# RWKV's last two side projections as split fp32r passes, one gate evacuated at another place, and the norms moved into the stages that use them

## The edit

The norm becomes a class whose parts run inside the blocks of RWKV and PEER, with readiness told by slices of the normed tensor. Side tiles f0 and f1 are rounded by ScalarE into a new tile `side_high` during the levels of the iteration before, and GpSimd writes their rests over the raw weights in the ring; TensorE then does three fp32r passes for each 128x128 block. The sigmoid that evacuates f3 is put ahead of the wait for the group norm's variance, with a square root of one column behind it. The last iteration gets a few more idle-time matmuls (`turn`).

```diff
+    class Norm:
+
+        VEC = 5
+
+        def __init__(self, tag, w, dst, buffers):
+            self.V, self.E, self.S, self.G = steps(tag + "_vec"), steps(tag + "_pe"), steps(tag + "_act"), steps(tag + "_pool")
+            self.w, self.dst = w, dst
+            self.sq, self.hw, self.rs, self.root = buffers
+            self.ss = banks[0][:, 0:T]
+
+        def scaled(self, engine, ks):
+            return engine.tensor_tensor(self.dst[:, ks], self.hw[:, ks], self.rs.unsqueeze(1).to_broadcast([P, ks.stop - ks.start, T]), ALU.mult)
+
+        def vector(self, v):
+            V, E, S, sq, rs = self.V, self.E, self.S, self.sq, self.rs
+            for k in range(0, KT // 2, 2):
+                v.tensor_tensor(sq[:, k:k + 2], h[:, k:k + 2], h[:, k:k + 2], ALU.mult).then_inc(V.sem, V.one(f"sq{k}"))
+            v.wait_ge(E.sem, E.at("ss"))
+            v.tensor_scalar(rs, self.ss, 1.0 / D, EPS, ALU.mult, ALU.add).then_inc(V.sem, V.one("ms"))
+            v.wait_ge(S.sem, S.at("root"))
+            v.reciprocal(rs, rs).then_inc(V.sem, V.one("rs"))
+            v.wait_ge(V.sem, V.now())
+            for a, b in ((0, 2), (2, self.VEC)):
+                self.scaled(v, slice(a, b)).then_inc(V.sem, V.one(f"x{a}"))
+
+        def tensor(self, te, idle):
+            V, E, S, sq = self.V, self.E, self.S, self.sq
+            turn(te, banks[1], 3)
+            for n, k in enumerate((0, 2, 4, 6)):
+                te.wait_ge(*((V.sem, V.at(f"sq{k}")) if k < KT // 2 else (S.sem, S.at(f"sq{k}"))))
+                for j in range(2):
+                    mm = te.matmul(self.ss, ones, sq[:, k + j, :], start=(n + j == 0), stop=(n + j == 4))
+            mm.then_inc(E.sem, E.one("ss"))
+            turn(te, banks[1], idle)
+
+        def scalar(self, a):
+            V, S, sq, hw, rs = self.V, self.S, self.sq, self.hw, self.rs
+            for k in range(KT // 2, KT, 2):
+                a.activation(sq[:, k:k + 2], h[:, k:k + 2], ACT.Square).then_inc(S.sem, S.one(f"sq{k}"))
+
+            def weighted(ks):
+                for k in ks:
+                    a.activation(hw[:, k], h[:, k], ACT.Copy, scale=self.w[:, k:k + 1]).then_inc(S.sem, S.one(f"hw{k}"))
+
+            a.activation(self.root, ones[:, 0:1], ACT.Sqrt).then_inc(S.sem, S.one())
+            weighted(range(self.VEC))
+            a.wait_ge(V.sem, V.at("ms"))
+            a.activation(rs, rs, ACT.Sqrt).then_inc(S.sem, S.one("root"))
+            weighted(range(self.VEC, KT))
+
+        def gpsimd(self, g):
+            g.wait_ge(self.S.sem, self.S.at(f"hw{KT - 1}"))
+            g.wait_ge(self.V.sem, self.V.at("rs"))
+            for a, b in ((self.VEC, self.VEC + 1), (self.VEC + 1, KT)):
+                self.scaled(g, slice(a, b)).then_inc(self.G.sem, self.G.one(f"x{a}"))
+
+        def ready(self, engine, k):
+            if k in (0, 2):
+                engine.wait_ge(self.V.sem, self.V.at(f"x{k}"))
+            if k in (self.VEC, self.VEC + 1):
+                engine.wait_ge(self.G.sem, self.G.at(f"x{k}"))
+
+        def all_ready(self, engine):
+            engine.wait_ge(self.V.sem, self.V.at("x2"))
+            engine.wait_ge(self.G.sem, self.G.at(f"x{self.VEC + 1}"))
+
...
+        norm = Norm("mixnorm", norm_w[:, 2 * l], xn, (zg[:, 0], zg[:, 1], zg[:, 2, 0], zg[:, 2, 1, 0:1]))
...
-                        if n < 2:
-                            te.wait_ge(loaded_f[n], 16 * i + 16)
...
                         if n < 2:
...
                         else:
                             te.wait_ge(*((VF.sem, VF.at("tap3", i)) if n == 2 else (SF.sem, SF.at("f0", i))))
                     if n < 2:
-                        mm = project(te, f_bank[n], F_SLOT + n, ks=range(2 * part, 2 * part + 2))
+                        if part % 2 == 0:
+                            te.wait_ge(side_rest, 4 * i + 2 * n + part // 2 + 1)
+                        for k in range(2 * part, 2 * part + 2):
+                            w_hi, w_lo = f32r(side_high[:, n, k * P:(k + 1) * P]), f32r(side_low[:, n, k * P:(k + 1) * P])
+                            x_hi, x_lo = (f32r(x_parts[:, x, k]) for x in range(2))
+                            te.matmul(f_bank[n], w_hi, x_hi, start=(k == 0), stop=False)
+                            te.matmul(f_bank[n], w_hi, x_lo, start=False, stop=False)
+                            mm = te.matmul(f_bank[n], w_lo, x_hi, start=False, stop=(k == KT - 1))
                         if part == 3:
                             mm.then_inc(EF.sem, EF.one(f"f{n}"))
...
+            def act_side_round(a, i, n):
+                a.wait_ge(loaded_f[n], 16 * i + 16)
+                for half in range(2):
+                    a.activation(f32r(side_high[:, n, W.cols(half)]), ring[:, F_SLOT + n, W.cols(half)], ACT.Copy).then_inc(side_rounded, 1)
+
+            def pool_side_rest(g, i, n):
+                for half in range(2):
+                    g.wait_ge(side_rounded, 4 * i + 2 * n + half + 1)
+                    g.tensor_tensor(f32r(side_low[:, n, W.cols(half)]), ring[:, F_SLOT + n, W.cols(half)],
+                                    side_high[:, n, W.cols(half)], ALU.subtract).then_inc(side_rest, 1)
...
-                    elif lev and y == 0:
+                    elif lev and (y == 0 or lev == 5):
...
+                        if not more:
+                            turn(te, b4, 1)
                         te.wait_ge(V.sem, V.at(f"S{q - 1}", i))
                         if q == 1 and more:
                             te.wait_ge(SA.sem, SA.at("a", i + 1))
                         te.matmul(b5[rows(hf), 0:P], KR[:, b, 0, rows(hf)], St, start=True, stop=True).then_inc(E.sem, E.one(f"R{q}"))
                         side(2 * q + 7)
+                        if not more:
+                            turn(te, b4, 1)
                         te.wait_ge(V.sem, V.at(f"R{q}", i))
...
+                norm.tensor(te, 15)
                 te.wait_ge(wload, 32)
                 for s in range(2):
-                    project(te, banks[2 + s][:, 0:T], 6 + s).then_inc(E0.sem, E0.one(f"lora{s}"))
+                    for k in range(KT):
+                        if s == 0:
+                            norm.ready(te, k)
+                        mm = project(te, banks[2 + s][:, 0:T], 6 + s, ks=range(k, k + 1))
+                    mm.then_inc(E0.sem, E0.one(f"lora{s}"))
...
                     if more and n == 1:
                         act_gates(a, i + 1)
+                        act_side_round(a, i + 1, 0)
                     if more and n in (2, 4):
                         act_piece(a, i + 1, n // 2 - 1)
                     if more and n == 2:
                         act_round(a, i + 1, "v")
+                        act_side_round(a, i + 1, 1)
...
+                act_side(a, i, 3)
+
+                a.activation(no_root, ones[:, 0:1], ACT.Sqrt).then_inc(S.sem, S.one())
                 a.wait_ge(V.sem, V.at("var", i))
                 a.activation(va4, va4, ACT.Sqrt).then_inc(S.sem, S.one("sd"))
-                act_side(a, i, 3)
...
+                norm.scalar(a)
                 for k in range(0, KT, KT // 2):
+                    if k:
+                        norm.all_ready(a)
+                    else:
+                        norm.ready(a, 0)
+                        norm.ready(a, 2)
                     a.activation(f32r(x_parts[:, 0, k:k + KT // 2]), xn[:, k:k + KT // 2], ACT.Copy).then_inc(x_high, 1)
                 act_round(a, 0, "r", "k")
+                act_side_round(a, 0, 0)
...
+                act_side_round(a, 0, 1)
...
+                norm.gpsimd(g)
                 G.prime(g)
-                with g.Fori(0, NI) as i:
+                for n in range(2):
+                    pool_side_rest(g, 0, n)
+                with g.Fori(0, NI - 1) as i:
                     pool_body(g, i)
+                    for n in range(2):
+                        pool_side_rest(g, i + 1, n)
+                pool_body(g, NI - 1)
...
+                norm.tensor(te, 15)
...
+                            if t == 0:
+                                norm.ready(te, k)
...
-                nc.sbuf_tensor("made_of_shapes64", [P, 9, CH], F32) as consts64:
+                nc.sbuf_tensor("made_of_shapes64", [P, 9, CH], F32) as consts64, \
+                nc.sbuf_tensor("side_high", [P, 2, KT * P], F32) as side_high:
+            side_low = nc.alloc_sbuf_tensor_at("side_low", [P, 2, KT * P], F32, offset=zg_at + 4 * (3 * KT * T + F_SLOT * KT * P))
             ident64, rmask64, lmask64 = consts64[:, 0], consts64[:, 1:3], consts64[:, 3:9]
-            rmsnorm("mixnorm", norm_w[:, 2 * l], xn, lambda sp: rwkv_first_tiles(sp, l))
...
-            rmsnorm("ffnnorm", norm_w[:, 2 * l + 1], xf[:, :], lambda sp: query_first_loads(sp, l))
```

More of the change, by code:

```diff
@@ L196, in _ @@
             sp.wait_ge(load_x, 48)
-    def rmsnorm(tag, w, dst, ahead=None):
-        V, E, S, G = steps(tag + "_vec"), steps(tag + "_pe"), steps(tag + "_act"), steps(tag + "_pool")
+    class Norm:
[52 more added lines that the diff above has]
```

(36 more changed lines are left out.)

## The computation

```python
def rmsnorm(x, w):
    y = x * lax.rsqrt(jnp.mean(x * x, axis=-1, keepdims=True) + 1e-6)
    return y * w

def hybrid_mixer(xn, w_in, ...):
    z = xn @ w_in
    u_lru, g_lru, qkv, z_gdn, alpha, beta_pre, z_rw, z_merge = jnp.split(z, IN_OFFSETS, axis=-1)
    y_a = rglru_branch(u_lru, g_lru, ...)      # causal conv of u_lru, scan, times gelu(g_lru)
    y_b = gdn_branch(qkv, z_gdn, alpha, beta_pre, ...)
    y_c = rwkv7_branch(z_rw, ...)              # recurrence over the tokens, 16 heads of 64
    g_a, g_b, g_c = jnp.split(jax.nn.sigmoid(z_merge + merge_b), 3, axis=-1)
    merged = g_a * (y_a @ p_lru) + g_b * (y_b @ p_gdn) + g_c * (y_c @ p_rwkv)
    return merged @ w_out

def reference(x, ...):
    h = x
    for l in range(2):
        h = h + hybrid_mixer(rmsnorm(h, norm_mix_w[l]), ...)
        h = h + peer_ffn(rmsnorm(h, norm_ffn_w[l]), ...)
    return rmsnorm(h, final_norm_w)
```

## Baseline

| | |
|---|---|
| time before, median of 3 runs | 3383.24 us (3376.41 to 3383.72) |
| profiled execution, its own time | 3370.82 us |
| its span in the trace | 3368.9 us |
| TensorE matmul busy | 3245.6 us, 96% |
| VectorE busy | 2270.9 us, 67% |
| ScalarE busy | 1673.8 us, 50% |
| GpSimd busy | 161.2 us, 5% |
| mean granted TensorE clock | 0.997 |

### Its profile

The page is one execution under the profiler, slowest core; times in us unless marked ns, Lnnn a source line. Parts: engine busy times, 40 slices in busy tenths (PEclk is TensorE's granted clock), DMA queues, the critical chain, the costliest instruction groups (busy, mean ns, idle before and its releaser), DMA issues. The chain is left out here.

```text
span 3368.9 us, 73580 instructions
## 1 busy us (share of the span) xinstructions
PE 3245.6 (96%) x24714; PEld 2813.4 (84%) x24714; DVE 2270.9 (67%) x5009; ACT 1673.8 (50%) x3549; POOL 161.2 (5%) x169
## 2 busy tenths in 40 slices
PE   8999999999999999999999999999999999999998
PEld 7777778889998888888878777888898978888886
DVE  5666666655886677777666665666658866777776
ACT  5445454433296555555544443544423955555554
POOL 0101101100000000000001101011000000000000
PEclk9999999999999999999999999999999999999999
DMA  3322323223323555555432323232242245555553
GB/s 130 96 74 80 109 78 104 88 82 144 107 81 128 190 187 187 187 189 192 155 127 66 99 68 104 82 107 75 94 169 83 75 149 188 187 187 191 191 190 126
DMA packets 122237, 433.35 MB, mean 129 GB/s; under 512 B 15744, under 2 KB 18048, under 8 KB 121344
## 3 DMA queue, kind: packets, MB, share of 16 engines
q1 hardware_dynamic: 122112, 431.74, 37.4%
HBM read 430.64 MB, written 1.05 MB: 128 GB/s over the span
## 5 line engine op out<-in xcount | busy, mean ns | idle before, releaser
L2265 PE MATMUL bank<-x_both,u_parts 128*128 128x512 f32 x1536 | 557.9, 397 | 1.4 <-DVE u_parts L2385 1.4
L2249 PE MATMUL bank<-v_parts,act_high 128*128 128x512 f32 x1024 | 405.6, 396 | 4.6 <-DVE v_parts L2390 3.4
L2251 PE MATMUL bank<-v_parts,act_low 128*128 128x512 f32 x1024 | 400.0, 391 | 0.0
L2261 PE MATMUL bank<-x_both,u_parts 128*128 128x256 f32 x1536 | 399.6, 281 | 0.0
L2250 PE MATMUL bank<-v_parts,act_high 128*128 128x512 f32 x1024 | 398.9, 390 | 0.0
L298 PE MATMUL bank<-x_parts,w_parts 128*128 128x256 f32 x1248 | 394.2, 316 | 1.5 <-DVE w_parts L286 1.5
L2385 DVE TENSOR_TENSOR u_parts<-u_raw,u_parts 128x512 fp32r<-128x512 f32 x384 | 265.4, 692 | 191.6 <-ACT u_parts L2320 191.5
L299 PE MATMUL bank<-x_parts,w_parts 128*128 128x256 f32 x1248 | 352.3, 282 | 0.0
L300 PE MATMUL bank<-x_parts,w_parts 128*128 128x256 f32 x1248 | 351.4, 282 | 0.0
L2390 DVE TENSOR_TENSOR v_parts<-v_raw,v_parts 128x512 fp32r<-128x512 f32 x512 | 329.7, 685 | 28.8 <-ACT v_parts L2327 25.6
L263 PE MATMUL bank<-arena,ring 128*128 128x256 f32 x1408 | 326.3, 385 | 19.8 <-ACT zg L793 9.7
(11 more groups left out here) (353 smaller groups left out, 5650.9 us busy)
## 6 DMA issues: line engine op xcount, KB each, us to landing
v_raw<-in_v SPq DMA_DIRECT2D x256, 512.0 KB, 3.5
u_raw<-in_u SPq DMA_DIRECT2D x192, 512.0 KB, 4.1
ring<-in_w_side SPq DMA_DIRECT2D x80, 512.0 KB, 3.5
ring<-in_w_gdn SPq DMA_DIRECT2D x64, 512.0 KB, 3.5
ring<-in_w_rwkv SPq DMA_DIRECT2D x48, 512.0 KB, 5.7
ring<-in_w_gdn_side SPq DMA_DIRECT2D x32, 512.0 KB, 3.5
ring<-in_u SPq DMA_DIRECT2D x32, 512.0 KB, 3.7
u_ring<-in_u SPq DMA_DIRECT2D x32, 512.0 KB, 3.5
```

The source lines that it names most:

```text
L2249: te.matmul(ps, f32r(w_hi), f32r(x_hi), start=start, stop=False, **kw)
L2251: return te.matmul(ps, f32r(w_lo), f32r(x_hi), start=False, stop=stop, **kw)
L2261: return te.matmul(banks[r % 4][:, T:2 * T], f32r(u_lo[:, cols]), f32r(xhigh[:, k]), start=False, stop=stop)
L2265: mm = te.matmul(banks[r % 4][:, :].rearrange("p (x t) -> p x t", x=2), f32r(u_hi[:, cols]), f32r(x_both[:, :, k]), start=(k == 0), stop=( ...
```

## Timing with the edit

The kernel needs nearly the same time, 0.29% less.

The changed kernel takes 3367.43 us, the median of five runs (3363.16 to 3375.12), against 3382.2 us before (3376.41 to 3383.72, five runs). The ratio is 0.9971, with a 95% interval of 0.9960 to 0.9982: 0.3% faster, some 10 us, where 28 us had been forecast. (The two medians as they stand are 14.8 us apart; the runs spread by 7 to 12 us.)

A forecast was written before the change was run, and what follows sets the result against it. The prediction took TensorE to bound the RWKV stage. Minus 18 us (split passes), 10 (gate) and 5 (norms), plus 3 for GpSimd's rests and 2 for roundings, gave minus 28 us: 3355 us, range 3335 to 3376 us.

The forecast's parts named there:

- the split passes: RWKV side tiles on TensorE: three fp32r passes a block save about 0.55 us a tile, 18 us over 32 tiles.
- the norms: Norm started by slices, so TensorE begins sooner: 1 to 2 us at each of four places, minus 5 us.
- the split's extra work: GpSimd's rests beside VectorE cost 3 us, eight half-tile roundings put into each stage's start 2 us.
- the gate's step: An iteration's first side tile: waits for the gate's evacuation vanish with the sigmoid ahead of the variance, minus 10 us.
- The strongest case against the forecast: Inversion levels: GpSimd's 7.7 us an iteration doubles VectorE's chain work, half exposed, 54 us, 3404 us; chance of slower 0.07.

## Looking back

### Why the prediction was wrong, and where it was right

The prediction said 3355 us (3335 to 3376), 28 us under before: minus 18 for the split passes, minus 10 for the gate, minus 5 for the norms, plus 5 for the split's extra work. The direction held and the time fell into the range, but the gain was 10 to 15 us, less than half or about half of the forecast. By the medians the split alone made the kernel before 7 us faster (3378.22 to 3370.85 us), the norms and the added idle-time matmuls another 15 us (to 3355.47), and the moved gate then took back 12 us (to 3367.43). So the range was met in part by luck: the norms' part won about 10 us more than forecast, against 22 us that the gate's term was off.

**The main cause: the gate's step had the wrong sign.** The change puts the sigmoid that evacuates one merge gate's tile (f3) ahead of the square root of the group norm, at an iteration's end. The forecast said that ScalarE idles there and can load its tables, so the moved sigmoid would cost nothing and spare TensorE 0.68 us an iteration. ScalarE did idle, for 2.29 us, but the table load for the sigmoid waited, with the sigmoid, for f3's last matmul. Behind that matmul came two table loads of 1.28 us, a 0.47 us sigmoid and a 0.2 us dummy ahead of the square root that the group norm needs. TensorE's wait for the group norm rose from 0.40 to 1.36 us, against the 0.68 us won at the gate, of which 0.30 us remained as idle time before the next iteration's first side tile (f0). The gate's part alone made the kernel before slower by 0.34% (11 us, 3391.82 us); the change without it took 3355.47 us, ratio 0.9935 where the change with it has 0.9971, a difference of 12 us. The net of the two waits, 51.78 less 51.30 us an iteration, makes 6.7 us of that in 14 iterations; the rest goes with the clock, which fell to half behind the longer pause in five iterations of the changed kernel and in none without the moved gate.

With the sigmoid's table loaded in the idle time by a sigmoid of one column, the kernel took 3352.84 us, ratio 0.9923, 25 us under the kernel before on the same chip: nearly the 28 us that the sum had promised for the change. That is not the gate's 10 us come true: repaired so, the moved gate is worth 0.47 us an iteration, 6.6 us, because 0.30 us of idle time before f0 stays, and the norms make up the difference.

The forecast's mistake can be read from the kernel before: a table load that follows an activation directly (1.28 us at 305.35 us, right behind the square root) says nothing of one whose activation must wait. Elsewhere in that trace loads stood on either side of their activation's wait: the one for the square root at line 700 ran while the sums were still open (load at 37.52 us, activation at 40.51 us, released by VectorE), and that for the sigmoid at line 689 began only when the matmul that it needed was done, after 0.27 us idle.

The Trainium skill, "ScalarE: Activation LUTs", section "What ACT_TABLE_LOAD costs", puts a load at about 1283 ns; the traces agree, at 1.28 us. The same section adds a drain of about 1380 ns to each switch; here the activation starts 0.01 to 0.02 us after the load's end (302.20 us after 300.90 + 1.28), so the measurement decides for 1.3 us a switch.

**The split passes: right.** 0.55 us a tile was forecast. Between the same neighbours the three stretches of an iteration shortened by 0.15, 0.59 and 0.43 us, 1.17 us for two tiles, and with the gate's part out an iteration took 51.30 in place of 52.40 us. Over 16 iterations that is 18 us, the forecast term.

**The split's extra work: under-sized, and in another place.** 5 us was forecast. With the split alone the 18 us won in the iterations left 7 us in the whole time, 11 us at equal clock, so the rest cost 7 to 11 us. A rest of half a tile took GpSimd 1.30 us, not the 1.9 us estimated from its masks. Beside it one VectorE operation on two SBUF operands (128x256) took 1.32 us in place of 0.42 us in most iterations, but TensorE did not wait longer for it. The cost fell on the start of the RWKV stage, which took 4.2 and 4.9 us longer in the two layers with the split alone. VectorE there in the changed kernel, while GpSimd worked on two rests from 35.84 us on:

```profile
35.79 1.47 DVE L753 TENSOR_SCALAR arena<-arena 128x256 f32<-128x256 f32 x1
37.18 1.48 DVE L754 TENSOR_TENSOR arena<-arena 128x256 f32<-128x256 f32 x1
```

and in the kernel before:

```profile
38.05 0.35 DVE L714 TENSOR_SCALAR arena<-arena 128x256 f32<-128x256 f32 x1
38.32 0.42 DVE L715 TENSOR_TENSOR arena<-arena 128x256 f32<-128x256 f32 x1
```

TensorE's wait for the squares that VectorE makes next grew from 0.37 to 2.55 us, in each layer, 4 us in all. What else lengthened that start with the split alone is not fully shown: a half-clock stretch of 3.4 us in each layer is part of it. The strongest case against the forecast, 54 us lost to these collisions on the inversion levels, did not come about.

**The norms: under-sized in front of PEER, nothing in front of RWKV.** 1 to 2 us at each of four places was forecast. In front of PEER it was more: from the start of GpSimd's product to the first matmul on the scores it took, in the second layer, 10.36 us before (2469.72 to 2480.08 us) and 5.57 us after (2478.68 to 2484.25 us), because TensorE starts on the first slices, and the pause of 2.92 us is gone, behind which the mean clock of 30 us was 0.94 before and is 1.00 after. In the first layer it went from 8.00 to 5.57 us. In front of RWKV the low-rank tiles finished sooner, the first gate matmul starting 9.53 us after GpSimd's product began in place of 12.65 us, but VectorE's delay above took that back: from the norm's reciprocal to the first mask it took 32.5 and 33.4 us in the two layers, against 33.4 and 32.4 us before.

**The clock: not in the sum.** In the profiled executions the mean clock was 0.997 before and 0.992 after. A mean of 0.992 means half speed for about 54 us of the span (2 x 0.008 x 3373), against 20 us before. Behind the pause at the group norm it fell in ten of 14 iterations with the gate's part alone in the kernel before, in five with the whole change, and in none of the kernel before or of the change without the gate's part; other half-clock stretches stand at the starts and ends of stages and in GDN. In the other runs it differed less: 0.993 to 0.996 with the change, 0.991 to 0.997 before. It therefore blurs the whole times by several us, and is probably one reason why gains of single iterations do not add up exactly.

### What to carry to other kernels

Before a ScalarE function of another table set is moved ahead of one on the path, look not only at its idle time but at what the moved function waits for: its table load may wait with it, and the function behind pays for two loads. A one-column call of the function, without a wait, placed where the engine idles, loads the table early; here it turned 0.3% into 0.8%. And a pause of one engine of the chain must be priced as the difference of both waits, the one removed and the one made.

### What the runs showed of the hardware

A pause 0.96 us longer cost more than itself: in the profiled execution of the kernel before with the gate's part alone, iterations with a half-clock stretch grew from 52.4 to 54.6 us, of which about 0.6 us is the net of the two waits, and the rest came with the clock at half behind the pause. GpSimd subtracted 128x512 elements into fp32r in 1.30 us, while 128x256 masks took it 0.96 us each, so an estimate by elements overshot by almost half. VectorE's operations of 0.35 and 0.42 us took 1.47 us each while GpSimd worked, a longer delay than the doubling that the masks had shown.
